# Expert outputs weighted at eviction and added row by row to an accumulator in memory, in place of a table of outputs and a final gather

**Profile.** How to read it: one execution, slowest core, us unless ns; L and a number is a source line. 1 busy time by engine, 2 the same in 40 slices (tenths; PEclk the granted TensorE clock), 3 DMA queues, 4 the chain that set the end, 5 groups by cost and what they waited for, 6 DMA issues and landing times. The chain is left out here.

```text
span 3074.3 us, 39394 instructions
## 1 busy us (share of the span) xinstructions
PE 2641.6 (86%) x12012; PEld 2023.1 (66%) x12013; DVE 1311.5 (43%) x1657; ACT 913.9 (30%) x1021; POOL 324.1 (11%) x293
## 2 busy tenths in 40 slices
PE   8779999989999976999999684899999899999700
PEld 2247657657657646999998552687777777887600
DVE  1211131131131233122231852766777776657368
ACT  0210020020010003222121300665676666556300
POOL 0000000000000000000000036111111111111055
PEclk9989999989989987999999797899999999999855
DMA  7541051042133103123121302998999998869388
GB/s 267 179 165 42 21 188 41 21 153 68 31 103 106 21 30 115 41 57 84 43 76 50 118 3 87 334 327 286 318 347 355 354 324 314 301 230 325 114 315 286
DMA packets 331513, 510.05 MB, mean 166 GB/s; under 512 B 15324, under 2 KB 259398, under 8 KB 331448
## 3 DMA queue, kind: packets, MB, share of 16 engines
q1 hardware_dynamic: 279256, 323.34, 33.0%
q0 software_dynamic: 38080, 134.41, 11.8%
q10 hardware_dynamic: 14112, 51.39, 4.6%
HBM read 391.47 MB, written 117.62 MB: 166 GB/s over the span
## 5 line engine op out<-in xcount | busy, mean ns | idle before, releaser
L620 PE MATMUL acc<-hT,slab 128*128 128x384 f32 (+1 forms) x1920 | 633.8, 484 | 11.1 <-DMA slab<-w_in 11.1
L620 PEld LDWEIGHTS acc<-hT,slab 128*128 128x128 f32 x1920 | 365.3, 196 | 242.9 <-issue 46.3
L1799 DVE TENSOR_TENSOR wgul<-raw,wguh 128x1536 fp32r<-128x1536 f32 (+1 forms) x192 | 296.2, 1578 | 93.5 <-ACT wguh L1723 91.3
L1723 ACT ACTIVATE wguh<-raw 128x1536 fp32r<-128x1536 f32 (+1 forms) x192 | 244.1, 1336 | 94.7 <-issue 57.8
L1624 POOL DMA_INDIRECT xg<-h_d,idx x98 | 143.3, 1462 | 815.0 <-PE acc L1645 804.2
L1650 PE MATMUL side<-wguh,xe1l 128*128 x392 | 162.7, 415 | 12.7 <-issue 11.2
L1650 PE MATMUL side<-wguh,xe0l 128*128 x392 | 164.9, 421 | 7.4 <-DVE wgul L1799 7.4
L765 ACT ACTIVATE oT<-side 128x256 f32<-128x256 f32 (+1 forms) x36 | 13.4, 371 | 501.4 <-PE side L682 455.9
L1806 DVE TENSOR_TENSOR wdl<-rawd,wdh 128x2048 fp32r<-128x2048 f32 x64 | 146.5, 2290 | 28.1 <-ACT wdh L1729 26.8
L1651 PE MATMUL side<-wgul,xe0h 128*128 x392 | 155.9, 398 | 0.0
L1652 PE MATMUL side<-wguh,xe0h 128*128 x392 | 155.9, 398 | 0.0
(11 more groups left out here) (323 smaller groups left out, 4454.7 us busy)
## 6 DMA issues: line engine op xcount, KB each, us to landing
raw<-we_gate SPq DMA_DIRECT2D x64, 1024.0 KB, 6.7
raw<-we_up SPq DMA_DIRECT2D x64, 1024.0 KB, 10.8
rawd<-we_down SPq DMA_DIRECT2D x64, 1024.0 KB, 6.8
y_d<-ys ACTq DMA_DIRECT2D x98, 512.0 KB, 4.9
y_d<-zero POOLq DMA_DIRECT2D x4, 8192.0 KB, 27.1
slab<-w_ada SPq DMA_DIRECT2D x16, 1536.0 KB, 7.5
slab<-w_in SPq DMA_DIRECT2D x48, 512.0 KB, 10.9
wr<-w_in SPq DMA_DIRECT2D x16, 512.0 KB, 6.9
```

What stands on the lines that cost most here:

```text
L620: return nc.tensor.matmul(g.acc[slot][:, i, 0:n], w[:, k, col:col + P], g.hT[:, k, s:s + n], start=(k == 0), stop=(k == KD - 1))
L1723: A(wgu[0][:, p, lo:hi, :], raw[p][:, lo:hi, :], ACT.Copy).then_inc(gu_hi, 1)
L1799: V.tensor_tensor(wgu[1][:, p, lo:hi, :], raw[p][:, lo:hi, :], wgu[0][:, p, lo:hi, :].bitcast(F32), ALU.subtract).then_inc(gu_lo, 1)
```

**Old kernel.**

| | us |
|---|---|
| median of 3 runs | 3072.86 |
| lowest and highest | 3070.54, 3079.89 |
| profiled execution: span from first to last instruction | 3074.3 |
| stage 5, first gather to last store issued | 1912.8 to 2916.7 |
| stage 6, first DMA issued to the end | 2927.9 to 3074.3 |

**Computes.**

```
scores = sigmoid(h @ router_w)                        # 64 experts
eidx = top 8 of scores + bias, within 4 of 8 groups   # per token
w = scores[eidx] / sum * 2.5
routed[t] = sum over its 8 experts e of  w[t,e] * ((silu(h[t] @ we_gate[e]) * (h[t] @ we_up[e])) @ we_down[e])
x = x + g2 * (routed + shared_expert(h));  y = rmsnorm(x) * final_norm_w
```

**Change tried.** The table `y_d` is gone. A new array `acc_d` in memory has one row for each token and 128 spare rows. In stage 4 it is filled with zeros (one DMA of 4.98 MB from POOL), and so are 128 spare rows of `h2_d`. The four zero fills of stage 2 are gone.

`tok_d` has two numbers for each slot: token number plus one, and the weight. The weights are picked before the slots, since the scatter needs both. After the transposes (four in place of two), three more small operations on DVE turn an empty slot into spare row 1088 + p, where p is its place in the block, so that the 128 indices of a block are all different. The weights of the slots come out as `wslot`, one column for each block.

In stage 5 ACT scales by the slot's weight while it evicts (`scale=` of L1750's operation). It no longer stores. POOL adds `ys[u]` to the 128 rows of `acc_d` that `idx` names, by an indirect DMA with an add, and it does so only when the add of the block before has landed, since two blocks can name the same row. The same wait frees `ys` of the block before. In POOL's program the gather of block b stands ahead of the add of block b - 5.

Stage 6 loads `acc_d` tile by tile in place of 72 gathers and 72 scale-and-add operations; it has 4 buffers of each tile, SP has only loads, and POOL stores the output.

```diff
-            for what, out in ((dest, d8f), (wn, g.w8)):
+            ch.step(V.tensor_scalar(slot_row[:, :, :, 0], tokid[:].unsqueeze(2).to_broadcast([P, NTT, TOPK]), 1.0, None, ALU.add))
+            for what, out in ((wn, slot_row[:, :, :, 1]), (dest, d8f)):
...
-            V.tensor_copy(g.idx[:], g.side[0][:, 0:NBLK]).then_inc(idx_done, 1)
+            ch.step(V.tensor_scalar(spare[:], bnum[:, 0:1], float(T + 1), None, ALU.add))
+            ch.step(V.tensor_scalar(empty[:], g.side[0][:, 0:NBLK], 0.0, spare[:, 0:1], ALU.is_equal, ALU.mult))
+            ch.step(V.scalar_tensor_tensor(out=empty[:], in0=empty[:], scalar=-1.0, in1=g.side[0][:, 0:NBLK], op0=ALU.add, op1=ALU.add))
+            V.tensor_copy(g.idx[:], empty[:]).then_inc(idx_done, 1)
+            V.tensor_copy(g.wslot[:], g.side[0][:, 2 * P:2 * P + NBLK]).then_inc(idx_done, 1)
...
+            def add(b):
+                c, u = divmod(b, 2)
+                pool.wait_ge(ys_ready[u], c + 2)
+                if b:
+                    pool.wait_ge(y_out[1 - u], 16 * (c + u))
+                    pool.sem_inc(ys_free[1 - u], 1)
+                pool.indirect_dma_start(out=g.acc_d, out_offset=bass.IndirectOffsetOnAxis(ap=g.idx[:, b:b + 1], axis=0),
+                                        in_=ys[u][:], in_offset=None, compute_op=ALU.add).then_inc(y_out[u], 16)
...
+            AHEAD = 5
+            for b in range(2 * NPAIR + AHEAD):
+                if b < 2 * NPAIR:
+                    when(gather, b)
+                if b >= AHEAD:
+                    when(add, b - AHEAD)
...
             def store(u, c, b):
                 act.wait_ge(y_mm[u], c + 2)
-                act.wait_ge(y_out[u], c * 16 + 16)
-                A(ys[u][:].rearrange("p (a c) -> p a c", a=2), yps, ACT.Copy).then_inc(ys_ready[u], 1)
-                act.wait_ge(ys_ready[u], c + 2)
-                act.dma_start(g.y_d[bass.ds(b * B_, B_), :], ys[u][:]).then_inc(y_out[u], 16)
+                act.wait_ge(ys_free[u], c + 1)
+                A(ys[u][:].rearrange("p (a c) -> p a c", a=2), yps, ACT.Copy, scale=g.wslot[:, bass.ds(b, 1)]).then_inc(ys_ready[u], 1)
...
-        R = 6
-        yg = [sb(f"yg{i}", [P, D]) for i in range(R)]
+        R = 4
...
+                sp.dma_start(base[t % R][0:n, :], g.base_d[s:s + n, :]).then_inc(b_in[t % R], 16)
+                if t >= R:
+                    sp.wait_ge(yo_ready, t - R + 1)
+                sp.dma_start(acc[t % R][0:n, :], g.acc_d[s:s + n, :]).then_inc(a_in[t % R], 16)
```

More of the change, by code:

```diff
@@ L1241, in stage4 @@
         gp = sb("gp", [P, 2])
-        trow = [sb(f"trow{i}", [P, P]) for i in range(2)]
+        trow = [sb(f"trow{i}", [P, 2 * P]) for i in range(2)]
         c0, c1, c2 = sem("c4_0"), sem("c4_1"), sem("c4_2")
@@ L1388, in _ @@
             pe.wait_ge(row_done, 1)
-            nc.tensor.transpose(g.side[0][:, 0:P], trow[0][:], g.ident[:])
-            nc.tensor.transpose(g.side[0][:, P:NBLK], trow[1][0:NBLK - P, :], g.ident[0:NBLK - P, 0:NBLK - P]).then_inc(tok_mm, 1)
+            for c in range(2):
+                nc.tensor.transpose(g.side[0][:, c * 2 * P:c * 2 * P + P], trow[0][:, c::2], g.ident[:])
+                mm = nc.tensor.transpose(g.side[0][:, c * 2 * P + P:c * 2 * P + NBLK], trow[1][0:NBLK - P, c::2],
+                                         g.ident[0:NBLK - P, 0:NBLK - P])
+            mm.then_inc(tok_mm, 1)
         @blk.scalar
@@ L1857, in stage6 @@
         sb = g.maker(st)
-        R = 6
-        yg = [sb(f"yg{i}", [P, D]) for i in range(R)]
-        base = [sb(f"base{i}", [P, D]) for i in range(2)]
+        R = 4
+        acc = [sb(f"ysum{i}", [P, D]) for i in range(R)]
+        base = [sb(f"base{i}", [P, D]) for i in range(R)]
+        yo = [sb(f"yo{i}", [P, D]) for i in range(R)]
         g2 = sb("g2b", [P, 2, D])
         fw = sb("fw", [P, D])
-        acc = [sb(f"ysum{i}", [P, D]) for i in range(2)]
         sqs = sb("sqs", [P, D])
@@ L1867, in stage6 @@
         rc = sb("rc", [P, NTT])
-        yo = [sb(f"yo{i}", [P, D]) for i in range(2)]
-        c_in = sem("c6_in")
-        b_in = [sem(f"b6_in{i}") for i in range(2)]
-        y_in = [sem(f"y6_in{i}") for i in range(R)]
-        add = sem("add6")
+        f_in, g_in = sem("f6_in"), sem("g6_in")
+        a_in = [sem(f"a6_in{i}") for i in range(R)]
+        b_in = [sem(f"b6_in{i}") for i in range(R)]
         x2m, x2_ready = sem("x2m"), sem("x2_ready")
@@ L1875, in stage6, with _ @@
         yo_ready = sem("yo_ready")
-        out_done = [sem(f"out{i}") for i in range(2)]
+        out_done = [sem(f"out{i}") for i in range(R)]
         blk = st.enter_context(nc.Block())
+        @blk.sync
+        def _(sp):
+            sp.dma_start(g2[:], g.g2_d.rearrange("w p d -> p w d")).then_inc(g_in, 16)
+            for t in range(NTT):
+                s, n = tok(t)
+                if t >= R:
+                    sp.wait_ge(x2_ready, t - R + 1)
+                sp.dma_start(base[t % R][0:n, :], g.base_d[s:s + n, :]).then_inc(b_in[t % R], 16)
+                if t >= R:
+                    sp.wait_ge(yo_ready, t - R + 1)
+                sp.dma_start(acc[t % R][0:n, :], g.acc_d[s:s + n, :]).then_inc(a_in[t % R], 16)
+                if t == 0:
+                    sp.dma_start(fw[:], a["final_norm_w"].rearrange("(o d) -> o d", o=1).to_broadcast([P, D])).then_inc(f_in, 16)
@@ L1879, in _ @@
         @blk.gpsimd
         def _(pool):
-            n_ = 0
-            for t in range(NTT):
-                n = tok(t)[1]
-                for k in range(TOPK):
-                    if n_ >= R:
-                        pool.wait_ge(add, n_ - R + 1)
-                    pool.indirect_dma_start(out=yg[n_ % R][0:n, :], out_offset=None, in_=g.y_d,
-                                            in_offset=bass.IndirectOffsetOnAxis(ap=g.dest8[0:n, t, k:k + 1], axis=0)
-                                            ).then_inc(y_in[n_ % R], 16)
-                    n_ += 1
@@ L1902, in _ @@
             for t in range(NTT):
                 s, n = tok(t)
-                if t >= 2:
-                    sp.wait_ge(x2_ready, t - 1)
-                sp.dma_start(base[t % 2][0:n, :], g.base_d[s:s + n, :]).then_inc(b_in[t % 2], 16)
-                if t >= 1:
-                    store(sp, t - 1)
-            store(sp, NTT - 1)
-            for i in range(2):
-                sp.wait_ge(out_done[i], 16 * (5 - i))
+                pool.wait_ge(yo_ready, t + 1)
+                dst = o["y_p"][0, s:s + n, :] if t < NT else o["y_s"].rearrange("b t d -> (b t) d")
@@ L1913, in _ @@
+                pool.dma_start(dst, yo[t % R][0:n, :]).then_inc(out_done[t % R], 16)
+            for i in range(R):
+                pool.wait_ge(out_done[i], 16 * len(range(i, NTT, R)))
         @blk.scalar
```

109 lines of the change are left out of this document (46 added, 63 removed).

**Predicted.** PE bounds most of the kernel, DMA stage 5's second stretch and DVE stage 6. Terms -11.1 + 14.6 + 54 + 3.2 - 92.7 = -32.0 give a span of 3042.3 and a forecast of 3041 us; range 3000 to 3170.

**After the run.** The edit saved 1.7% of the run time.

| | before | after |
|---|---|---|
| median of 4 runs each, us | 3075.38 | 3019.56 |
| lowest and highest | 3070.54, 3079.89 | 3013.37, 3025.6 |
| ratio, with its 95% interval | | 0.9834 [0.9814, 0.9855] |
| span of the profiled execution | 3074.3 | 3023.5 |

The changed kernel is 1.7% faster. The forecast was 3041. The sign held, and so did the mechanism in its outline; the gain is 50.8 us of span where 32.0 were forecast. Several terms were off, and they partly cancel.

What follows compares the result with a forecast made beforehand.

Steps and rivals of the forecast that it cites:

- the break-even: Stage 5: 10.47 us a block, an add landing in over 10.2 us, beyond which the change loses.
- Rival A: Stage 5: each add waiting for the one before becomes the bound, making the kernel slower, 3144 us at 11.2 landing; chance 0.35.
- the chain: Stage 5: each add waits for the previous one's landing; 10.0 us a block, +8 in first and +8 in third stretch.
- Rival B: Stage 5: the add's read lies beside its write, so the stage keeps its pace; 2990 to 3005 us, chance 0.13.
- the second stretch: Stage 5, 2200 to 2500 us, 29 blocks: DMA sets the pace; 10.41 us a block forecast to become 11.7.
- Adds, cost on the DMA engines: Stage 5: an add's extra read takes 1.31 us of all engines per block, +38 us from 2200 to 2500 us.
- In the second stretch that has no cover: Stage 5, 2200 to 2500 us: DMA share 1.00 taken as full, so 29 x 1.31 = +38 us is paid.
- At worst the 15 us: Stage 4's new zero fills: 0, since issued before the router's tables are needed; at worst 15 us for 5 MB.
- Weights before slots: End of stage 4: weight picks delay POOL's scatters by 12.9 us, transposes and small operations add 1.7; sum +14.6.
- Stage 2: Start of stage 2: without the first zero fill PE's wait for a weight slab goes, -11.1 us; other three fills 0.
- Last add: Seam of stages 5 and 6: the last add's landing replaces the last store's; +3.2 us, bounds 1.0 and 5.9.
- Stage 6: Stage 6: 146.4 us becomes 53.7, -92.7, DMA setting the pace at 4.45 us a tile; 50 if DVE does.

Runs made afterwards that it cites:

- the two accumulators: Early-fill kernel with even and odd blocks adding to two arrays, waiting for the previous add only after issuing the next; 2994.75 us, ratio 0.9754 to the kernel before.
- the early fill: Changed kernel with the zero fill of acc_d moved from stage 4 to stage 2, in four shares from 128 partitions; 3001.25 us, ratio 0.9778 to the kernel before.
- the swap alone: Kernel before with only the eight weight picks put ahead of the eight slot picks; 3083.94 us, ratio 1.0048.
- The first fill moved alone: Kernel before with only the first of stage 2's four 8 MB zero fills issued after the first head's slabs arrived; 3065.16 us, ratio 0.9983.
- the ordinary load for each block: Changed kernel with a plain indirect write for the add, plus one unused 512 KB load per block; 3037.46 us, ratio 0.9883 to the kernel before.
- the picks in turn: Changed kernel with weight and slot picked in turn for each k, and POOL's scatters ordered by k; 3007.55 us, ratio 0.979 to the kernel before.

**Why the prediction was right, and where its terms were not.**

**What held.** Stage 6 is where the change pays and stage 5 where it costs, the add is no slower than the break-even, and the sign follows from that. Rival A needed a landing over 10.2 us; it was 9.0, and with the two accumulators the chain proved to cost some 4 us at most. POOL's gathers still end on PE's transposes, as was said for that case. Rival B would have shown in 10.4 us a block of the second stretch, the forecast in 11.7: it was 11.0. The read did not lie beside the write, since the engines' work grew in full.

**What was luck.** It is in part chance that the total missed by only 19 us. Stage 5 was put 35.5 us too dear, and the fill's 20.3 us, put at 0, went against that. With the fill's cost right and the rest as it was, the miss would have been 39 us.

**Adds, cost on the DMA engines: +38, measured +18.8.** This is the largest miss. The engine time of an add was right, to 0.1 us (2.6 against 1.31 + 1.31). What failed is the step "In the second stretch that has no cover". It read a mean share of 1.00 as full engines, and they are full at 1.06 or 1.07: between 0.99 before and 1.05 after lies the half that was not paid, in slices where PE had set the pace. The same reading made "0.89 into 1.03, 3% of 9.68" of the first stretch: its share went to 1.00, and the time from block 0 to block 24 was 232.3 us where it had been 232.1.

The Trainium skill, "Collectives: The Full Stack", section "The bandwidth ceiling: the fold count and why AG ≠ RS ≠ AR", has the adding transfers of a reduce-scatter run at half the rate of an all-gather's copies, because each needs two source reads. In engine time the adds of these runs agree, though they are one core's and no collective: 2.6 us against 1.31. It doesn't follow that the kernel pays the difference: of 38 us it paid 19.

**The chain: +16, measured +0.4.** That is what the first and third part of stage 5 lost together. Landing was put at 9.7 and measured 9.0 (9.2 in the first part and 8.6 in the third, at the median), so a block's floor is 9.5 and 8.9, below the 9.68 and 9.80 that PE sets. The other price in the prediction, 4.4 us for an add, was far too low: the fastest took 6.0. The forecast loss rested on the 0.2 to 0.3 us by which an estimated 10.0 stood over these.

**"At worst the 15 us": measured +20.3.** Both ends were wrong. The price was taken at 353 GB/s, and the fill out of 64 partitions had 4.98 MB / 34.1 us = 146 GB/s of its own. And the reason for the 0 looked at the wrong readers: it named the router's tables, while the stores of `ht` from two buffers stand in the same DMA engines, and PE waits for them within microseconds. The kernel with the early fill shows that 19 us of it can be had back.

**Weights before slots: +14.6, measured +11.4.** The delay of 12.9 us at the start of the scatters is there. Put at nothing was that the scatters get faster by it, by 1.6 us, since no picks run beside them any more; the swap alone is 11.1 by its trace. The two transposes and three operations were put at 1.7 and hardly show: from the operation that stands at L1484 before (L1489 in the changed kernel) to the first gather it is 128.0 us, and 127.6 with the swap alone.

**Stage 2: -11.1, measured -8.7.** The wait is gone. In the profile of after stage 1 ended 4.9 us later (154.19 against 149.30). Over fourteen profiles of kernels that don't differ in stage 1, it ended anywhere from 149.0 to 155.4, so that is chance. From there to the first `ht` it is 13.6 us less than before, and 9.4 to 13.9 less in the six profiles with no fill in stage 2 and no other edit ahead of that mark, around the 11.1 of the forecast. The first fill moved alone gave 7.0 by these marks and 5 to 6 by the times. So what the three other fills cost, put at nothing, is some 2 to 7 us by these marks.

**Last add: +3.2, measured +5.4.** POOL's 63 branches over what is not in use weren't counted. With them grouped the seam is 3.7 us shorter.

**Stage 6: -92.7, measured -97.9.** I had DMA set the pace at 4.45 us a tile, at 353 GB/s. It moved 399 here, and DVE sets the pace, at 3.8: that is the case "if DVE sets the pace: 50".

The weight of A, 0.35, was too high: its evidence was the slowest gathers, where the chain follows the mean.

**What to carry to other kernels.**

A DMA share near 1.0 over hundreds of microseconds doesn't price further traffic at its full engine time. Read the share in slices of 10 us first: here full engines read 1.06 to 1.07, the mean was 0.99, and this gap of some 7% of 312 us took up half of the adds' work. One ordinary load added to each block measures the slack as well. A fill that "nobody needs yet" costs what it delays in the same DMA engines: look for stores from small double buffers behind it, and put it where PE has work that waits for no transfer. And when an edit moves a DMA within a loop, look at the last iteration too, since that is where it meets the next stage.

**What the runs showed of the hardware.**

- An indirect DMA with an add takes 2.6 us of all 16 engines for 0.52 MB against 1.31 for a store, lands in 6.0 / 9.0 / 11.4 us (plain: 3.3 / 7.5 / 9.4), and takes POOL 1.57 us to issue (plain: 0.97). The GB/s row doesn't count its read.
- The share row goes above 1 where the engines are full, with adds and without: up to 1.07 in slices of 10 us of the kernel before, up to 1.08 in the changed kernel. With the ordinary load for each block, 371 GB/s flowed at share 1.04.
- A fill from 64 partitions, beside other traffic: all together 282 GB/s at share 1.02; from 128 partitions 421 GB/s at the same share.
- POOL needs about 0.15 us for a branch over an absent gather or add (63 of them in 9.7 us), and they count when they stand after the last transfer.
- Indirect scatters that POOL issues while DVE is busy with its picks take 1.26 us at the mean with the picks in turn, and 1.27 or 1.28 for five of them in the kernel before; afterwards they take 0.96.
